# S5's last steps in pairs behind the projection units, and the first attention one unit earlier

### Which function is being tuned?

```python
h = rmsnorm(x, norm_mix[l])
proj = h @ w_in[l]
(u, dq, dk, dv, iq, ik, iw, rq, rk, rv, rg) = jnp.split(proj, split_pts, axis=-1)
y_a = s5_mixer(u, ...)          # diagonal state space scan, gelu, then y * sigmoid(y @ glu_w + glu_b)
y_b = dsa_attention(dq, dk, dv, iq, ik, iw, rel_bias)   # softmax over the 256 best keys of the indexer
y_c = retention(rq, rk, rv, rg, ret_gn[l])
x = x + jnp.concatenate([y_a, y_b, y_c], axis=-1) @ w_out[l]
gate, up = jnp.split(rmsnorm(x, norm_ffn[l]) @ w_ffn_in[l], 2, axis=-1)
x = x + (jax.nn.silu(gate) * up) @ w_ffn_out[l]
```

### Which lines change?

Behind units 9 to 12 stand S5's steps 6 and 7, 8 and 9, 10 and 11, 12 and 13, where before behind units 9 to 14 stood 6; 7 and 8; 9 and 10; 11 and 12; 13; 14 and 15. Steps 14 and 15 and the first attention step come behind unit 13 instead of unit 14. Rounds 10 and 11 of block 3 come behind steps 14 and 15. The other attention steps are dealt out again over units 14 to 17, and 11 entries instead of 17 stand behind the last unit.

```diff
-    out += place(main[:14], ret[3:5] + prep[:1], ret[5:7] + prep[1:2] + two[:1], ret[7:9] + prep[2:3] + two[1:3],
+    out += place(main[:13], ret[3:5] + prep[:1], ret[5:7] + prep[1:2] + two[:1], ret[7:9] + prep[2:3] + two[1:3],
                  ret[9:11] + prep[3:4] + two[3:],
                  ret[11:12] + s5[:1] + three[:2], s5[1:2] + ret[12:13] + three[2:4], ret[13:] + s5[2:3] + three[4:5],
-                 s5[3:4] + prep[4:5] + three[5:6], s5[4:6] + prep[5:], s5[6:7] + three[6:8], s5[7:9] + three[8:9],
-                 s5[9:11], s5[11:13] + three[9:10], s5[13:14] + three[10:12])
+                 s5[3:4] + prep[4:5] + three[5:6], s5[4:6] + prep[5:], s5[6:8] + three[6:8], s5[8:10] + three[8:9],
+                 s5[10:12], s5[12:14] + three[9:10])
     att = [attend_steps(0, 0, b) for b in range(TT)]
     side = blend(att[0] + att[1] + att[2], three[12:]) + att[3] + [("attend_end", 0, 0, s) for s in range(2)]
-    out += place(main[14:], *[s5[14:] + side[:2], side[2:8], side[8:14], side[14:21], side[21:]])
+    out += place(main[13:], *[s5[14:] + three[10:12] + side[:2], side[2:7], side[7:13], side[13:19], side[19:27], side[27:]])
```

### What does the profiler show before the change?

How to read it: one execution, slowest core, us unless ns; L and a number is a source line. 1 busy time by engine, 2 the same in 40 slices (tenths; PEclk the granted TensorE clock), 3 DMA queues, 4 the chain that set the end, 5 groups by cost and what they waited for, 6 DMA issues and landing times.

```text
span 2594.7 us, 34756 instructions
## 1 busy us (share of the span) xinstructions
PE 2515.0 (97%) x13515; PEld 1997.8 (77%) x13515; DVE 1370.1 (53%) x2559; ACT 1136.5 (44%) x1726; POOL 1319.2 (51%) x818
## 2 busy tenths in 40 slices
PE   8998979999999999999999999999999999999998
PEld 6777657778777877788777887777887788888887
DVE  3788766987852226842421395589786322211112
ACT  5242355676545433324344422466755453322222
POOL 3432245464645654545555632554655457565654
PEclk9998999999999999999999999999999999999999
DMA  6241112232222353223322342222222225233332
GB/s 169 83 150 42 50 50 90 61 94 74 76 69 66 99 163 98 81 82 90 90 76 81 88 135 58 81 66 82 78 78 63 68 66 203 77 107 101 102 117 89
DMA packets 385666, 232.92 MB, mean 90 GB/s; under 512 B 29592, under 2 KB 371552, under 8 KB 383072
## 3 DMA queue, kind: packets, MB, share of 16 engines
q1 hardware_dynamic: 385136, 229.62, 29.8%
q10 hardware_dynamic: 368, 1.08, 0.1%
HBM read 213.88 MB, written 14.69 MB: 88 GB/s over the span
## 4 chain that ended last, share of the span: by engine, by line
PE 83%; DVE 12%; ACT 2%; issue 2%; DMA 0%; POOL 0%; DVEq 0%; ACTq 0%; SPq 0%
PE psum L1873 79%; PE psum L2203 2%; DVE scores L1431 2%; DVE top L1429 2%; DVE scores L1413 1%; DVE search_i L1453 1%; DVE xs L1245 0%; PE psum L2232 0%; ACT xs L1118 0%; PE psum L2028 0%; DVE scratch L1538 0%; DVE h_lo L1310 0%; PE psum L2307 0%; DVE tmp L1306 0%; ACT xs L1100 0%
## 5 line engine op out<-in xcount | busy, mean ns | idle before, releaser
L769 POOL TENSOR_TENSOR w_lo<-w_raw,w_hi 128x1024 fp32r<-128x1024 f32 (+2 forms) x408 | 902.8, 2213 | 1132.5 <-ACT w_hi L883 1132.4
L1873 PE MATMUL psum<-h_hi,w_hi 128*128 128x512 f32 x1984 | 796.7, 402 | 21.3 <-DVE tmp L1385 8.2
L883 ACT ACTIVATE w_hi<-w_raw 128x1024 fp32r<-128x1024 f32 (+2 forms) x408 | 397.5, 974 | 899.5 <-PE psum L1873 855.6
L1873 PE MATMUL psum<-h_lo,w_hi 128*128 128x512 f32 x1984 | 765.3, 393 | 0.9 <-POOL h_lo L777 0.9
L1873 PE MATMUL psum<-h_hi,w_lo 128*128 128x512 f32 x1984 | 515.7, 391 | 0.0
L1873 PEld LDWEIGHTS psum<-h_hi,w_hi 128*128 128x128 f32 x1984 | 375.4, 189 | 134.7 <-issue 43.9
L1873 PEld LDWEIGHTS psum<-h_lo,w_hi 128*128 128x128 f32 x1984 | 375.0, 189 | 79.0 <-issue 2.2
L1873 PEld LDWEIGHTS psum<-h_hi,w_lo 128*128 128x128 f32 x1984 | 374.1, 189 | 76.9
L1245 DVE TENSOR_TENSOR xs<-xs,psum 128x512 f32<-128x512 f32 x160 | 110.0, 688 | 330.5 <-PE psum L1873 319.6
L1873 PE MATMUL psum<-a_hi,w_hi 128*128 128x512 f32 x704 | 279.3, 397 | 1.1 <-DVE xs L1245 1.1
L1873 PE MATMUL psum<-a_lo,w_hi 128*128 128x512 f32 x704 | 274.6, 390 | 0.0
(11 more groups left out here) (333 smaller groups left out, 3066.1 us busy)
## 6 DMA issues: line engine op xcount, KB each, us to landing
w_raw<-in_w_ffn_in_dram SPq DMA_DIRECT2D x176, 512.0 KB, 3.8
w_raw<-in_w_ffn_out_dram SPq DMA_DIRECT2D x96, 384.0 KB, 3.1
w_raw<-in_w_in_dram SPq DMA_DIRECT2D x68, 512.0 KB, 3.8
w_raw<-in_w_out_dram SPq DMA_DIRECT2D x32, 512.0 KB, 3.6
x_half<-xs SPq DMA_DIRECT2D x8, 1024.0 KB, 6.1
xs<-x_half SPq DMA_DIRECT2D x8, 1024.0 KB, 6.8
w_raw<-in_w_ffn_out_dram SPq DMA_DIRECT2D x32, 256.0 KB, 2.7
out_dram<-mixed SPq DMA_DIRECT2D x8, 512.0 KB, 4.3
```

Source lines behind the costliest of these rows:

```text
L769: eng.tensor_tensor(w_lo(u, n), w_raw[:, u % 3, 0:n], w_hi[:, u % 2, 0:n].bitcast(F32), ALU.subtract).then_inc(sems["weights_ready"], 1)
L883: act(w_hi[:, u % 2, 0:n], w_raw[:, u % 3, 0:n], ACTF.Copy).then_inc(sems["hi_ready"], 1)
L1873: return eng.matmul(out_, lhsT, rhs, start=start, stop=stop, skip_group_check=True)
```

### What were the times without the change?

| | us |
|---|---|
| median of 3 runs | 2590.75 (2588.12 to 2592.52) |
| profiled execution | 2596.5, span 2594.7 |
| TensorE busy | 2515.0 (97%) |
| VectorE busy | 1370.1 (53%) |
| ScalarE busy | 1136.5 (44%) |
| GpSimd busy | 1319.2 (51%) |

### What was predicted before the run?

TensorE was taken as nearly always busy, with time set by which waits for VectorE and ScalarE its units cover; 3.6 - 1.2 + 4.5 - 1.2 + 1.5, about 7 us more, gave 2597.5 us, range 2589 to 2604.

### Did it help?

Run time went up by 0.51%.

| | before | after |
|---|---|---|
| median, us | 2590.75 (2588.12 to 2592.52) | 2607.1 (2606.07 to 2608.67) |
| ratio, 95% interval | | 1.0051 (1.0034 to 1.0067) |
| span of the profiled execution, us | 2594.7 | 2606.5 |
| TensorE busy, us | 2515.0 | 2516.4 |
| VectorE busy, us | 1370.1 | 1373.6 |

The two medians in the table are 16.4 us apart. The ratio of 1.0051 is smaller than their quotient (1.0063): it would put the kernel before at 2593.9 us, close to the 2593.54 us that it had over 25 executions taken with the first four experiments. By the ratio the change costs 0.51%, some 13 us, and the kernel is slower, as was thought likeliest. TensorE's busy time hardly moved (1.4 us more): nearly all of the loss is waiting.

What follows compares the result with a forecast made beforehand.

Steps and rivals of the forecast that it cites:

- a unit counts only as cover over a wait: On TensorE, what counts is whether a unit of about 5.5 us still stands over each wait for VectorE or ScalarE.
- The small S5 terms: Around S5's steps 6 to 10: 2.2 us for GELU and about 1.4 for masking lost, 0.34 and 0.87 us restored.
- The wait before step 13: Before S5's step 13: one unit less over VectorE's chain opens 4 to 6 us of waiting; 4.5 taken.
- The two rounds moved in front of the first attention: Two rounds now stand before the first attention's maxima, costing 1 to 3 us; 1.5 in the sum.
- What attention wins by its extra unit: In the attention stretch: the saved unit covers one more hand-over, worth about 1.2 us.
- nothing behind takes the loss back: Behind attention: no slack to recover the loss of about 7 us, since the output projection needs the attention.
- The way to the other side: VectorE's rounds and ScalarE's chain set attention's end: moved unit free (5.5 us), S5 waits under 4 us, 2588 us; faster 0.10.

Runs made afterwards that it cites:

- the first four experiments: S5's pairs alone; changed kernel with step 13 behind unit 13; shorter VectorE chain in the changed kernel and in the kernel before: ratios 1.0050, 1.0037, 1.0022, 1.0003.

### Why was the prediction right, and which of its terms were mis-sized?

The main cause of the loss is the wait before S5's step 13. Between steps 8 and 13 VectorE works through one unbroken chain of 28.7 us (29.9 us after, with one selection round drawn into it). The kernel before gave TensorE just as much work in that time: step 13 started at 288.1 us, with no wait. The change took one projection unit (5.5 us, 24 matmuls) out from above this chain. TensorE then stood still for 5.86 us, and the matmuls behind the wait took 5.23 us instead of 3.77, 7.3 us together, of the 10.8 us that the stretch from S5's step 6 to the output projection lost. With 5.8 us of VectorE's chain left out that stretch shrank by 7.2 us in the changed kernel (137.1 against 144.3), while the kernel before, with the same left out, did not change (133.6 against 133.5, time ratio 1.0003). With step 13 put back behind one more unit, the wait fell to 0.46 us. With only the missing unit, without the new pairs of steps 6 to 10 and with the moved rounds back, the wait was still 5.21 us.

The time. 2597.5 us was forecast, with 2589 to 2604 as the range and slower as the likeliest outcome at 0.60. The ratio of 1.0051 (1.0034 to 1.0067) puts the changed kernel some 13 us over the kernel before; its own three runs had a median of 2607.1 us, above the upper end of the range. By the ratio, laid on the 2590.75 us that the forecast started from, it would be 2604 us, at that upper end. So the direction and the mechanism were right and the size was half to two thirds of what came: 7 us were forecast, the traces give 10.8 us in the stretch that the change touches, and the ratio gives 13. That the sum came as near as it did is in part luck, as the misses partly offset one another: step 13 cost 2.8 us more than set down and the moved rounds 2.9 more, while attention gave back 2.3 more. Point by point:

- **That a unit counts only as cover over a wait** held. TensorE's busy time went from 2515.0 to 2516.4 us; what moved is which waits were covered and which matmuls ran slowly behind them.
- **The small S5 terms** held: 2.2 us for GELU and 1.4 for the masking were forecast, less 0.34 and 0.87. The trace of the changed kernel shows 2.19 us ahead of step 7's transposes and 1.46 us ahead of step 9, and the two old waits are gone: 2.4 us net, as forecast.
- **The wait before step 13** was the right term, mis-sized: 4.5 us was taken, out of 4 to 6, and it cost 7.3. Two steps failed. First, fewer of GpSimd's weight subtractions (they make the low part of each weight tile) were supposed to disturb VectorE in the chain. Two of VectorE's instructions were stretched in the kernel before (2.57 and 2.88 us at 270.84 and 284.36) and two again after (2.34 us at 274.71, 2.71 us at 288.39). Without that relief the forecast's own entries give the wait that came: 28.7 + 1.5 us of chain less 22.9 us of TensorE's work and 1.4 us for the masking is 5.9 us. Second, the clock: nothing was set down for what a long wait does to the matmuls behind it, 1.46 us here.
- **The two rounds moved in front of the first attention** were the right term too: 1 to 3 us was forecast, with 1.5 in the sum. With the rounds put back the stretch shrank by 3.4 us, and by some 4.5 us if the slower step 13 of that execution is set aside. The wait itself was 2.34 us. The four transposes behind it took 1.38 instead of 0.60 us, at a granted clock of 1.00: this is still waiting, as ScalarE's exponentials that feed them came one by one, 0.34 us apart (320.01, 320.37, 320.71, 321.05), where in the kernel before they were done by 311.5, ahead of the transposes at 312.19. Only the rest is the clock (the next logits 1.23 instead of 0.71 us, the next unit 6.6 instead of 5.5).
- **What attention wins by its extra unit** was put too low: 1.2 us was taken for one covered hand-over, 3.5 us came. The waits of 0.84 and 1.24 us ahead of two steps in the middle of attention went (one of 0.69 us came), the transposes behind the first took 1.04 instead of 1.81 us (at a granted clock of 1.00 in both), and the steps behind the second ran at full clock: values of 16 matmuls in 1.09 instead of 1.98 us, the row factors of 8 in 1.16 instead of 1.69 us. These last 1.4 us are the clock and not the cover as such: with S5's pairs alone and attention in its old order the same values stood behind a wait of 1.23 us, the clock stayed at 1.00, and they took 1.09 and 1.16 us. Against that execution the extra unit wins 2.9 us (attention took 70.7 us there and 71.35 before).
- **That nothing behind takes the loss back** held: from the output projection's start to the end both profiles need the same 2217 us to within 1 us (2594.7 less 377.3, 2606.5 less 389.8).
- **The way to the other side** (attention is set by VectorE and ScalarE, so that the unit moved in is free) did not come: 3.5 of its 5.5 us were free.

The measured terms are 2.4 + 7.3 + 4.4 - 3.5, or 10.6 us, beside the 10.8 of the traces (the 4.4 being the wait of 2.34, 0.8 for the transposes, 0.5 for the logits and 1.0 for the unit, less 0.2 for a shorter wait next to it). What of the remaining 2 us between this and the ratio's 13 is real stays open: the interval of the ratio is 9 to 17 us, and the start of step 6 moves between 243.1 and 247.8 us from execution to execution.

Two behaviours of the chip in this account are described by the Trainium skill. In "SBUF — State Buffer", section "SBUF: two separate sides", it says that a VectorE instruction with two SBUF inputs and a GpSimd instruction that reads SBUF share a port pair, which the one that starts first holds whole while the other is blocked. The trace agrees: the VectorE instruction that took 2.71 us instead of 0.69 at 288.39 stands beside a weight subtraction of GpSimd that ran from 287.80 for 2.76 us, and ends 0.54 us behind it:

```profile
287.80 2.76 POOL L769 TENSOR_TENSOR w_lo<-w_raw,w_hi 128x1024 fp32r<-128x1024 f32 x1 [10.89 <-ACT w_hi L883]
```

In "TensorE: Matmul & The Clock Gate", section "Wait — 56ns, not 53.3ns?", it gives 426.7 ns from start to start of 512-column matmuls at 1.2 GHz and 215.7 ns at 2.4 GHz. The trace agrees at the lower level: behind the 2.34 us wait the unit's first matmuls start 0.43 us apart (324.67, 325.10, 325.53), at a granted clock of 0.50. At full clock they start 0.23 us apart here (327.01, 327.24, 327.47), a little more than the page has, and for this kernel the measured spacing holds.

### What carries over to other kernels?

A unit of matmuls between two steps is worth what it covers there, so before moving it, add up the other engine's chain between the last hand-over to it and the one back, and compare with TensorE's work in between: equal sums, with a step that starts 0.1 us after its input is ready and shows no wait, mean that the full length of the unit comes back as a wait (5.2 to 5.9 us here, for a unit of 5.5). Set down the matmuls behind a long wait as well, since they ran at the lower clock here and added 1.5 to 2.7 us to waits of 5 to 6 us. And put filler work of the other engine, such as the selection rounds, where that engine stands idle (17.7 us were free here) and not right ahead of what TensorE waits for.

### What did the runs show of the hardware that was not expected?

The cost of the clock behind a wait varies for the same wait. After 5.85 us of waiting step 13's 128 matmuls took 5.23 us in the changed kernel's profile, 6.48 us with S5's pairs alone and 6.43 us with the rounds moved back, against 3.77 us at full clock; the granted clock over them was 0.71 in the first. Behind the 5.21 us wait of the kernel with one unit less it was 0.56, and they took 6.51 us. Shorter waits did it too: 2.19 us of waiting for GELU in front of the gating matmuls made them 8.80 instead of 7.03 us long, at a granted clock of 0.81, while the same 2.19 us in front of step 7's transposes were followed by a stretch at 1.00. What separates the two was not tried.

For the long waits the traces show where the difference lies, in windows of 0.5 us. In the changed kernel the clock fell to 0.50 at 288.7, 3.8 us before the wait ended, and was back at 1.00 at 295.5: more than half of the low stretch fell into the wait, where it cost nothing. With S5's pairs alone it fell at 289.3, only 1.1 us before the wait ended, and was back at 296.0, so most of it fell on step 13's matmuls. Why it fell 2.1 us into the one wait and 4.7 us into the other stays open.
